# One opening stage: token squares taken on arrival, gates on column strips and in columns, tiles on two queues

## The diff under test

The three stages become one block, `opening`. Tiles go to six slots, the even ones issued by SP, the odd ones by POOL; POOL also loads the gate weights, the gain and the heads' two vectors behind tile 5. The conv rows come behind tile 4 and are turned after tile 8. The first head's weights are issued on SP's queue behind tile 16, ahead of the small vectors; POOL scales them at its end. ScalarE squares each tile as it lands, tokens on partitions, with the row sum as a second output, and then copies its half; the transposes use two pairs of banks. Ln and Exp run on 17 columns, one for each tile. VectorE places the roots on the diagonals of 17 identity matrices, and products with ones spread them into `rstd`. The gate product uses column strips, four strips of 512 tokens with 32 weight columns (eight used), and is turned back so that tokens lie on partitions; sigmoid and softplus run on 68 columns, the prefix sums are one product with a triangle and one for the sample. A last transpose makes the rows for `scr_g`. All loads, stores, waits and products of the new function:

```diff
+def opening(nc, k, io):
...
+        SLOTS = 6
...
+        xrow = sbuf("xrow", [P, SLOTS, D_MODEL])
+        conv_rows = sbuf("conv_rows", [28, 3 * HD])
+        junk, sums, rcol = sbuf("junk", [P, 2, D_MODEL]), sbuf("sums", [P, TILES + 1]), sbuf("rcol", [P, TILES + 1])
+        diag = xrow.rearrange("p a n -> p (a n)")[:, 0:(TILES + 1) * P].rearrange("p (t n) -> p t n", t=TILES + 1)
+        gw = sbuf("gw", [P, KT, 32])
+        grow, grow_s = sbuf("grow", [P, 512]), sbuf("grow_s", [32, TS])
+        logit = sbuf("logit", [P, 2 * H, TILES + 1])
+        z, soft, g = [sbuf(n, [P, H, TILES + 1]) for n in ("gz", "gsoft", "gg")]
+        by_tile, g_rows = sbuf("g_by_tile", [P, TILES + 1, H]), sbuf("g_rows", [(TILES + 1) * H, P])
+        heads, until = sbuf("head_bias", [P, 2, H]), sbuf("until", [P, P])
...
+        def load_tile(eng, t):
+            if t >= SLOTS:
+                eng.wait_ge(s["x_turned"], 2 * (t - SLOTS + 1))
+                eng.wait_ge(s["squared"], t - SLOTS + 1)
+            src = io.x_prompt[0, t * P:(t + 1) * P, :] if t < TILES else io.x_sample.rearrange("b l d -> (b l) d")
+            eng.dma_start(xrow[0:width(t), t % SLOTS, :], src).then_inc(x_loaded[t % SLOTS], 16)
         @block.sync
         def _(sp):
+            sp.dma_start(k.pack, io.c_pack).then_inc(s["const_loaded"], 16)
+            for t in range(0, TILES + 1, 2):
+                load_tile(sp, t)
+                if t == 4:
+                    sp.dma_start(conv_rows[0:24, :], io.state_delta_conv[0].rearrange("b r c -> (b r) c")).then_inc(s["rows_loaded"], 16)
+                    sp.dma_start(conv_rows[24:28, :], io.conv_w[0]).then_inc(s["rows_loaded"], 16)
+            load_weights(sp, k, io, ("A", 0), s["w_loaded"])
             for dst, src in vectors:
+                sp.dma_start(dst, src).then_inc(s["vec_loaded"], 16)
+            sp.wait_ge(s["rows_kept"], 1)
+            sp.dma_start(io.scr_g[:, 0:T].rearrange("h (t p) -> t h p", p=P), g_rows[0:TILES * H, :]).then_inc(s["stored"], 16)
+            sp.dma_start(io.scr_g[:, T:NT], g_rows[TILES * H:, 0:TS]).then_inc(s["stored"], 16)
+            sp.wait_ge(s["vec_loaded"], 16 * len(vectors))
+            sp.wait_ge(s["stored"], 32)
+        @block.gpsimd
+        def _(pool):
+            for t in range(1, 2 * (SLOTS // 2), 2):
+                load_tile(pool, t)
+            pool.memset(gw, 0.0).then_inc(s["gw_zero"], 1)
+            pool.wait_ge(s["gw_zero"], 1)
+            wv = io.w_in_even[0].rearrange("(k p) c -> p k c", p=P)
+            pool.dma_start(gw[:, :, 0:2 * H], wv[:, :, 2048:2056]).then_inc(s["gw_loaded"], 16)
+            pool.dma_start(k.g_even, io.norm_even[0].rearrange("(k p) -> p k", p=P)).then_inc(s["gw_loaded"], 16)
+            pool.dma_start(heads[:, 0, :], io.a_log[0].unsqueeze(0).broadcast_to([P, H])).then_inc(s["gw_loaded"], 16)
+            pool.dma_start(heads[:, 1, :], io.dt_bias[0].unsqueeze(0).broadcast_to([P, H])).then_inc(s["gw_loaded"], 16)
+            for t in range(2 * (SLOTS // 2) + 1, TILES + 1, 2):
+                load_tile(pool, t)
+            pool.wait_ge(s["gw_loaded"], 64)
+            scale_weights(pool, k, k.g_even, 0, s["w_loaded"], s["w_scaled"])
+            pool.wait_ge(s["w_scaled"], 1)
         @block.tensor
         def _(pe):
+            def turn_rows():
+                pe.wait_ge(s["rows_loaded"], 32)
+                for j in range(12):
+                    last = pe.transpose(k.ps[7][:, j * 28:(j + 1) * 28], conv_rows[:, j * P:(j + 1) * P], k.c("ident")[0:28, 0:28])
+                last.then_inc(s["rows_turned"], 1)
+            pe.wait_ge(s["const_loaded"], 16)
             for t in range(TILES + 1):
+                n = width(t)
                 pe.wait_ge(x_loaded[t % SLOTS], 16 * (t // SLOTS + 1))
+                for half, copied in ((0, "left_copied"), (1, "right_copied")):
+                    if t >= 2:
+                        pe.wait_ge(s[copied], t - 1)
                     for j in range(4):
                         kk = 4 * half + j
+                        last = pe.transpose(k.ps[2 * (t % 2) + half][:, j * P:j * P + n], xrow[0:n, t % SLOTS, kk * P:(kk + 1) * P],
                                             k.c("ident")[0:n, 0:n])
+                    last.then_inc(s["x_turned"], 1)
+                if t == 8:
+                    turn_rows()
+            pe.wait_ge(s["gw_scaled"], 1)
+            pe.wait_ge(s["left_copied"], TILES + 1)
+            pe.wait_ge(s["right_copied"], TILES + 1)
+            for j in range(KT):
+                for n in range(4):
+                    pe.matmul(k.ps[4][32 * n:32 * n + 32, :], gw[:, j, :], k.xT[:, j, n * 512:(n + 1) * 512], start=(j == 0), stop=(j == KT - 1))
+            for j in range(KT):
+                last = pe.matmul(k.ps[5][0:32, 0:TS], gw[:, j, :], k.xT[:, j, T:NT], start=(j == 0), stop=(j == KT - 1))
...
+            pe.wait_ge(s["diag_made"], 1)
+            for n in range(4):
+                pe.matmul(k.ps[n], k.c("ones"), diag[:, 4 * n:4 * n + 4, :].rearrange("p t n -> p (t n)"), start=True, stop=True).then_inc(s["spread"], 1)
+            pe.wait_ge(s["rows_copied"], 1)
+            pe.matmul(k.ps[7][:, 0:TS], k.c("ones")[0:TS, :], diag[0:TS, TILES, 0:TS], start=True, stop=True).then_inc(s["spread"], 1)
+            pe.wait_ge(s["gates_kept"], 2)
+            for n in range(4):
+                last = pe.transpose(k.ps[6][:, n * P:(n + 1) * P], grow[:, n * P:(n + 1) * P], k.c("ident"))
+            pe.transpose(k.ps[5][0:TS, 0:32], grow_s, k.c("ident")[0:32, 0:32]).then_inc(s["gates_turned"], 1)
+            pe.wait_ge(s["decay"], 1)
+            pe.wait_ge(s["rstd_kept"], 5)
+            pe.matmul(k.ps[4][:, 0:TILES * H], until, g[:, :, 0:TILES].rearrange("p h t -> p t h"), start=True, stop=True)
+            pe.matmul(k.ps[5][0:TS, 64:64 + H], k.c("s_prefix")[0:TS, :], g[0:TS, :, TILES], start=True, stop=True).then_inc(s["summed"], 1)
+            pe.wait_ge(s["kept"], 1)
+            pe.transpose(k.ps[7][0:(TILES + 1) * H, 0:P], by_tile.rearrange("p t h -> p (t h)"), k.c("ident")).then_inc(s["rows_ready"], 1)
         @block.vector
         def _(dve):
+            d = Order(dve, s["order"])
+            dve.memset(sums, 1.0).then_inc(s["cleared"], 1)
+            dve.memset(by_tile, 0.0)
+            dve.memset(logit, 0.0)
             for t in range(TILES + 1):
+                n = width(t)
+                dve.wait_ge(s["x_turned"], 2 * t + 1)
                 dve.tensor_copy(k.xT[:, 0:4, t * P:t * P + n],
+                                k.ps[2 * (t % 2)].rearrange("p (j n) -> p j n", j=4)[:, :, 0:n]).then_inc(s["left_copied"], 1)
+                if t == 9:
+                    dve.wait_ge(s["rows_turned"], 1)
+                    dve.tensor_copy(k.conv_cols.rearrange("p a b -> p (a b)"), k.ps[7][:, 0:336]).then_inc(s["rows_copied"], 1)
+                if t == 10:
+                    dve.wait_ge(s["gw_loaded"], 64)
+                    dve.tensor_tensor(gw, gw, repeat(k.g_even, 2, 32), ALU.mult).then_inc(s["gw_scaled"], 1)
+                    dve.tensor_tensor(until, k.c("ones"), k.c("later"), ALU.subtract)
+            dve.wait_ge(s["rooted"], 1)
+            dve.wait_ge(s["x_turned"], 2 * (TILES + 1))
+            dve.tensor_tensor(diag, repeat(k.c("ident"), 1, TILES + 1), repeat(rcol, 2, P), ALU.mult).then_inc(s["diag_made"], 1)
...
+            dve.tensor_copy(grow, k.ps[4]).then_inc(s["gates_kept"], 1)
+            dve.tensor_copy(grow_s, k.ps[5][0:32, 0:TS]).then_inc(s["gates_kept"], 1)
+            dve.wait_ge(s["gates_turned"], 1)
+            dve.tensor_tensor(logit[:, :, 0:TILES].rearrange("p r (s c) -> p r s c", c=4),
+                              k.ps[6].rearrange("p (c s r) -> p r s c", c=4, s=4)[:, 0:2 * H],
+                              repeat(rcol[:, 0:TILES].rearrange("p (s c) -> p s c", c=4), 1, 2 * H), ALU.mult)
+            d.after(dve.tensor_scalar(logit[0:TS, :, TILES], k.ps[5][0:TS, 0:2 * H], rcol[0:TS, TILES:], None, ALU.mult))
+            dve.tensor_tensor(z, logit[:, H:, :], repeat(heads[:, 1, :], 2, TILES + 1), ALU.add).then_inc(s["logits"], 1)
+            dve.wait_ge(s["spread"], 5)
+            for n in range(2):
+                dve.tensor_copy(k.rstd[:, n * 512:(n + 1) * 512], k.ps[n]).then_inc(s["rstd_kept"], 1)
+            dve.tensor_copy(k.rstd[:, T:NT], k.ps[7][:, 0:TS]).then_inc(s["rstd_kept"], 1)
+            dve.wait_ge(s["tanh_done"], 1)
+            dve.tensor_scalar(k.gate_cols[:, 0, :, :], logit[:, 0:H, :], 0.5, 0.5, ALU.mult, ALU.add)
+            dve.wait_ge(s["decay_act"], 4)
+            d.after(dve.tensor_scalar(z, z, 0.0, None, ALU.max))
+            d.after(dve.tensor_tensor(z, z, soft, ALU.add))
+            d.after(dve.tensor_tensor(g, z, repeat(heads[:, 0, :], 2, TILES + 1), ALU.mult))
+            dve.tensor_scalar(g, g, -1.0, None, ALU.mult).then_inc(s["decay"], 1)
+            dve.wait_ge(s["summed"], 1)
```

(78 more changed lines are left out.)

152 lines of the change are left out of this document (3 added, 149 removed).

## What the kernel has to compute

```python
def rms_norm(x, g):
    y = xf * lax.rsqrt(jnp.mean(xf * xf, -1, keepdims=True) + EPS)
    return y.astype(x.dtype) * g

h = rms_norm(x, norm_g)
aq, ak, av, az, ab, aa, bq, bk, bv, bg = split_cols(h @ w_in, EVEN_SPLITS)
beta = jax.nn.sigmoid(ab)
g = -jnp.exp(a_log) * jax.nn.softplus(aa + dt_bias)
```

## Where the time went without the edit

| | us |
|---|---|
| three runs | 4490.56, 4495.5, 4501.35 |
| median | 4495.5 |
| profiled execution | 4494.21 |
| its span in the profile | 4492.4 |
| TensorE busy in the span | 4079.9 (91%) |
| VectorE, ScalarE, POOL busy | 1704.5, 945.0, 146.9 |

### Its profile

One profiled execution on the slowest core, in us unless ns is written; L12 is line 12 of the kernel. 1 busy time (PEld: TensorE's weight loads), 2 busy tenths in 40 slices (PEclk: granted clock), 3 DMA queues, 4 the chain that ended last, 5 costly groups with the idle time before them and its releaser, 6 DMA issues. The chain is left out here.

```text
span 4492.4 us, 58269 instructions
## 1 busy us (share of the span) xinstructions
PE 4079.9 (91%) x23602; PEld 2521.3 (56%) x23602; DVE 1704.5 (38%) x3829; ACT 945.0 (21%) x1526; POOL 146.9 (3%) x67
## 2 busy tenths in 40 slices
PE   5899989999899899799999999999999997899896
PEld 2475665857555555454565656566565655344443
DVE  2364554637321321212243333424141425444442
ACT  2232332322210110111222222222222222000111
POOL 0000000000000000000000000000000000000000
PEclk8899989999899899899999999999999998999897
DMA  4001020000614524400101010101010103889886
GB/s 107 10 6 44 6 44 5 19 26 6 184 31 164 168 53 157 117 31 2 47 19 38 19 38 19 38 22 38 22 59 0 59 19 106 278 283 305 285 293 219
DMA packets 251328, 380.32 MB, mean 85 GB/s; under 512 B 23433, under 2 KB 154318, under 8 KB 248362
## 3 DMA queue, kind: packets, MB, share of 16 engines
q1 hardware_dynamic: 190934, 186.91, 14.5%
q10 hardware_dynamic: 51408, 157.31, 10.3%
q0 software_dynamic: 8720, 32.38, 2.1%
HBM read 328.96 MB, written 114.56 MB: 99 GB/s over the span
## 5 line engine op out<-in xcount | busy, mean ns | idle before, releaser
L484 PE MATMUL ps<-xT,big 128*128 128x416 f32 x2560 | 908.9, 517 | 13.8 <-PEq L152 9.2
L1586 PE MATMUL ps<-xT,big 128*128 128x416 f32 x2560 | 902.2, 513 | 0.0
L484 PEld LDWEIGHTS ps<-xT,big 128*128 128x128 f32 x2560 | 491.0, 192 | 428.8 <-issue 424.2
L1586 PEld LDWEIGHTS ps<-xT,big 128*128 128x128 f32 x2560 | 484.8, 190 | 397.8 <-issue 397.3
L1742 DVE TENSOR_TENSOR big<-ps,rstd 128x416 f32<-128x416 f32 x160 | 94.7, 592 | 800.0 <-PE ps L1586 800.0
L2127 PE MATMUL ps<-o_words,big 128*128 128x512 f32 x512 | 288.8, 653 | 27.1 <-DVE xT L2275 14.0
L1663 PE MATMUL ps<-vtok,wt 128*128 128x128 f32 x1696 | 237.2, 280 | 24.5 <-DVE wt L1816 24.0
L1384 PE MATMUL ps<-big,wout 128*128 128x416 f32 x640 | 227.1, 517 | 18.8 <-DMA big<-scr_o 18.8
L1663 PEld LDWEIGHTS ps<-vtok,wt 128*128 128x128 f32 x1696 | 208.9, 192 | 37.8 <-DVE wt L1816 37.0
L2218 DVE STREAM_TRANSPOSE big<-rstd 128x512 f32<-128x512 f32 x312 | 207.6, 691 | 57.4 <-DMA rstd<-in_cache_fox_k 43.4
L499 DVE TENSOR_TENSOR big<-ps,rstd 128x416 f32<-128x416 f32 x100 | 59.1, 591 | 446.0 <-PE ps L484 445.9
(11 more groups left out here) (415 smaller groups left out, 4867.7 us busy)
## 6 DMA issues: line engine op xcount, KB each, us to landing
rstd<-in_cache_fox_k SPq DMA_DIRECT2D x256, 256.0 KB, 4.3
vring<-in_cache_fox_v ACTq DMA_DIRECT2D x256, 256.0 KB, 4.6
out_win_k_sample<-in_cache_win_k ACTq DMA_DIRECT2D x8, 4088.0 KB, 29.7
out_win_v_sample<-in_cache_win_v ACTq DMA_DIRECT2D x8, 4088.0 KB, 41.8
big<-in_w_in_even SPq DMA_DIRECT2D x32, 512.0 KB, 10.9
big<-in_w_in_odd SPq DMA_DIRECT2D x32, 512.0 KB, 6.8
o_words<-scr_o POOLq DMA_DIRECT2D x8, 2048.0 KB, 11.3
rstd<-in_cache_win_k SPq DMA_DIRECT2D x56, 256.0 KB, 6.1
```

The costliest lines, as they stand in the source:

```text
L484: last = pe.matmul(k.ps[banks[at % 2]][:, 0:CH], k.w[:, j, m * P:(m + 1) * P], k.xT[:, j, n * CH:(n + 1) * CH], start=(j == 0), stop=(j == ...
L1586: last = pe.matmul(k.ps[PBANK[at % 2]][:, 0:CH], k.w[:, j, m * P:(m + 1) * P], k.xT[:, j, n * CH:(n + 1) * CH], start=(j == 0), stop=(j == ...
```

## A guess before measuring

The opening was taken as a chain of waits, one engine at a time, with TensorE alone bounding what follows. L484 moving from 136 to 64 saves 72 us: 4494.2 to 4422.2, plus 1.3 gives 4423.5; range 4414 to 4441, chance 0.82.

## Measured

The kernel now needs 1.6% less time.

| | before | after |
|---|---|---|
| median of the runs | 4494.95 us (4490.56 to 4501.35, 4 runs) | 4424.21 us (4418.67 to 4428.23, 4 runs) |
| profiled execution: time, span | 4494.2, 4492.4 us | 4428.23, 4426.2 us |
| start of the first projection | 136.03 us (L484) | 64.38 us (L468) |

The ratio is 0.9841 [0.9823, 0.9858]: 71 us less. From the heads on, a line of the changed kernel carries the old number less 16.

The account below looks back on a forecast made before the run.

Parts of the forecast that it names:

- the loop: Opening's tile loop: ScalarE sets the pace at 1.80 us a tile, 30.7 us in all, from 10 to 40.7 us.
- the gates: Gate matmuls after the tiles: 16 sets of four strips at full clock, 7.5 us with sample columns; 13.6 at half clock.
- the wait behind POOL: VectorE's bias add or following steps held while POOL scales the first head's weights: 0 to 3.1 us, up to 5; 1.5 taken.
- rival 1: Loads, not ScalarE, pace the tiles: 2.7 instead of 1.8 us each, 14 us more, 4438; chance 0.11.
- nothing on the path: Small gate loads of 2304 pieces on POOL's queue: 15 us of room before VectorE needs them at tile 10, no cost.
- a sign of being wrong: Listed trace signs against the forecast: ScalarE waiting for loads, sets 1.7 us apart, VectorE standing at tile 10, a later stage longer.
- rival 2: Gate matmul strips run one behind another: 27.5 instead of 6.9 us, 4444; chance 0.04.
- the end moves with L468: Whole program: whatever the opening loses, the first projection's start and the program's end move by as much, 72 us.
- rival 3: VectorE and the tiles stand at tile 10 until POOL's four small loads land; slower, 4505 if at 110 us; chance 0.02.
- rival 4: The first head waits for something else, so the shift is lost and time stays near 4495; chance 0.01.
- the sum: Time sum for the opening: a second load queue gives the tiles nothing; what it may cost was left out.

## Afterwards

### Why the prediction was right, and where its steps were wrong

**The time.** 4423.5 predicted, 4424.21 measured; L468 at 64, measured 64.38 and 67.42. The main argument holds: the opening is a chain with nothing beside it, and its end moves the rest. That 64 came out to within half a us is luck: the loop was 5.1 us shorter than I had it, the gates 1.8 and the wait behind POOL 2.8 us longer, and these cancel. The nearness of 4423.5 has some luck in it too, since between the profiled executions part of what the opening won is given back (below).

**The loop: mis-sized, and the short pieces put at nothing.** I added the durations of ScalarE's three records, 1.80 us; they overlap at their ends, and a tile is 1.52. Over 17 tiles that is 4.8 of the 5.1 us in the table. The Trainium skill (ScalarE: Activation LUTs, What ACT_TABLE_LOAD costs) says that ACTIVATEs back to back overlap by about 93 ns; three records make 0.28 us, and the trace shows 1.06 + 0.19 + 0.57 against 1.53. I had missed that. With the true pace, the supply at 1.57 us, which I put aside as less than 1.80, was no longer out of the way: rival 1 came true in part, in one of two profiles of the changed kernel, by 4 us of the 14. I had written "nothing on the path" for the 2304 short pieces, because VectorE would not stand waiting for them; what they hold up is the tiles, the reason that rival 1 named. In five of the seven profiles of this loop ScalarE waited for a tile, which the prediction had named as a sign of being wrong; the 25.6 us of the first profile is the shortest loop of the seven. And the start has a term that I left out: ScalarE's table load of 1.28 us stands between the landing of tile 0 (9.10) and the first Square.

**The gates: the mechanism right, the clock wrong.** I took the full clock, 7.5 us; the clock granted from 35 to 40 us was 0.66, and it took 9.3, inside the bounds that I gave. For the first 3 us the sets lay 0.85 us apart, then 0.43, the two prices that I had read. That the strips go beside each other, against rival 2, is shown by the 24.3 us without it; that the time was then 4443.41, where rival 2 had put 4444, is partly chance.

**The wait behind POOL: right place, wrong size.** I said 0 to 3.1, up to 5, and took 1.5; it was 4.3. The end of the scaling, put at 52 to 56, came at 54.96. What failed is the time of the add, 52.9, which the shorter loop made 50.5, while the scaling didn't come earlier with it: the weights were issued at 27.23 instead of 29.2, but took 20.7 us to the scaling instead of 15.4 to 19.8. With the scaling in parts the add took 1.94, 1.40 and 0.28 us in three profiles. The rule of the Trainium skill (SBUF — State Buffer, Who interferes with whom) that I set beside the row, a lock for a whole instruction, agrees with that: VectorE waits for the instruction that runs, not for the four. That section also names copy, cast and tensor_scalar, in modes that use both port pairs, as able to contend; the 6.08 us of L344, a tensor_scalar, agree.

**That the end moves with L468: wrong by 5.6 us.** I let the end move by as much as L468, 71.65 us; between the profiled executions it was 66.0. The prediction named what would show this, a later stage that is longer, but put no price on it. Behind the first projection of the second group of heads the lead is 67.2 us, so 4.4 us are gone by then (2.7 in the second profile of the changed kernel): the first projection at half clock takes 1.27, and TensorE waits longer for a head's weights. Group of the head projections (count | busy us, mean ns | idle before, by releaser), in the kernel before, the changed one and the one with parts in all even heads:

```profile
L484 PE MATMUL ps<-xT,big 128*128 128x416 f32 x2560 | 908.9, 517 | 13.8 <-PEq L152 9.2 <-POOL big L475 3.3 <-ACTq L152 1.2
```

```profile
L468 PE MATMUL ps<-xT,big 128*128 128x416 f32 x2560 | 913.3, 518 | 22.3 <-PEq L152 16.1 <-POOL big L459 6.2
```

```profile
L478 PE MATMUL ps<-xT,big 128*128 128x416 f32 x2560 | 912.3, 518 | 17.3 <-PEq L152 13.3 <-POOL big L468 3.9
```

Of these, 1.2, 4.2 and 4.2 us stand ahead of the very first projection. Of the others, the wait for the scaling itself grew from 3.3 to 6.2 us, and the one at the start of the second group from 9.2 to 11.95; in the last head before that one, a product on VectorE met a scaling and took 6.84 us, where it took 4.99 before and takes 1.21 alone:

```profile
1095.15 7.57 POOL L459 TENSOR_TENSOR big<-big,g_even 128x4096 f32<-128x4096 f32 x1 [255.16 <-DMA big<-in_w_in_even]
...
1096.96 6.84 DVE L934 TENSOR_TENSOR raw<-raw,g_tile 128x1024 f32<-128x1024 f32 x1 [1.12 <-PE ps L729]
```

The scalings of the first group moved by 68.6 to 69.4 us, TensorE's last products before the second group by 71.3: TensorE came earlier than its weights. The two longer waits add up to more than is lost; what came back between them I haven't traced. With parts the two waits are 3.9 and 9.2, near those before the change. But the parts aren't shown to be the reason: in the profile with parts in the second group alone they are 3.4 and 9.2 with whole scalings, of which that one was over (1097.72) before the product began (1098.79). Whether the two meet differs from one kernel's profile to another's. After that the profiles lie 66 to 69 us apart from stage to stage; what is left there I can't tell from the scatter of executions, 10 to 15 us. Why the loads of the weights moved less than TensorE in the first head stays open.

**The other rivals.** VectorE at tile 10 found the small loads landed (rival 3 fell). The first projection started with its operands there (rival 4 fell). One queue paced as well as two, as the sum had it, as far as ScalarE's own pace lets that be seen.

### What to carry to other kernels

Price a chain on one engine by the distance from start to start where the trace has two such records in a row, not by adding durations. When one limit of a loop is lowered, work out the next one anew: two limits close to each other, here ScalarE's 1.52 us and the loads, take turns from run to run. A long GpSimd instruction with both ends in SBUF, set beside a VectorE chain, belongs in pieces: here that was a few lines, and worth 8 to 15 us by the ratios, of which 7.3 are shown in place, in the second group of even heads.

### What the runs showed that I had not expected

With loads of 40 KB in 2304 short pieces among them, the transfers fell from 406 to 134 GB/s at a full DMA share, and the short pieces were 10.8 to 11.7 us under way. Four pieces of 1024 columns cost GpSimd 7.45 us where the whole took 7.01, and gave the kernel 8 to 15 us back. In the second profile of the changed kernel a wait of TensorE for tiles was followed by a granted clock of 0.56 from 20 to 25 us; its loop is 4.0 us longer than the other's, of which ScalarE's waits for loads show 1.3.
